# Seven products for eight in the q, kv, z and merge-gate projections of a hybrid decoder trunk

## The chip, the core and the metric

The kernel runs on one core of one Trainium2 chip. The metric is the device time of one execution, in microseconds (us). TensorE (PE) multiplies, VectorE (DVE) and ScalarE (ACT) take results out of PSUM and do the elementwise work, GpSimd (POOL) issues stores and fills a few tables, SyncE (SP) issues nearly all loads. Each engine runs its own instructions in program order; semaphores order them against each other.

## What is computed

Two layers. In each, the input (512 prompt tokens and 8 x 8 sample tokens, 576 together, 1024 wide) is normalised and multiplied by one wide weight matrix; the columns feed three token mixers and three merge gates:

```python
h = rmsnorm(x, norm_g)
proj = h @ w_in                       # (576, 1024) @ (1024, 7712), fp32
lru_x, lru_z, nsa_q, nsa_kv, nsa_z, nsa_g, dn_qkv, dn_z, dn_a, dn_b, merge_g = split(proj)
out_lru = (rg_lru(conv(lru_x)) * silu(lru_z)) @ w_lru_out
out_nsa = ((g0 * o_cmp + g1 * o_slc + g2 * o_win) * silu(nsa_z)) @ w_nsa_out
out_dn  = (rmsnorm(gated_delta(dq, dk, dv)) * silu(dn_z)) @ w_dn_out
mg = sigmoid(merge_g)                 # three gates of 1024 columns
y = (mg[0] * out_lru + mg[1] * out_nsa + mg[2] * out_dn) @ w_out
x = x + y
```

The outputs are x after both layers and the new caches and states. Everything is fp32.

## The kernel before

**Dense units.** The wide projection is cut into chunks of 128 output columns, and the 576 tokens into two halves of 288. One chunk and one half are a unit: eight matmuls (one for each 128 of the 1024 inner columns) of weights 128x128 from `ring` and 288 tokens from `hT`, summed in one PSUM bank. The list `UNITS` holds all units of a layer in their order: the lru and DeltaNet inputs, q (4 chunks), kv (6), the z of attention (`nz`, 4) and of DeltaNet (`dz`, 4), and then for each branch in the order lru, DeltaNet, attention and for each of 8 chunks a merge-gate unit `mg` of eight matmuls followed by an output unit `ow` of four (weights from `owr`). At the end come the units of `w_out`. A unit uses PSUM bank 0 or 1 by turns, so unit u waits in `evicted(u - 2)` (L781) until unit u-2 has been taken out of its bank. Each unit is taken out by one engine named in the list: q by VectorE, kv, nz and dz by ScalarE; a gate becomes a tanh on ScalarE in `sg`, and VectorE multiplies it with the output unit and, for the second and third branch, adds to `mT`.

**Filling.** The dense units are a stream (`dense`, L785). TensorE's program goes through the three mixers (DeltaNet chunks with a triangular inverse by levels, attention over the prompt in 64 units and 71 slots, attention of the samples in four rounds k2 = 0 to 3 of two sequences), and between their steps `fill(n, end)` (L845) emits n matmuls of the stream, not past unit `end`; `dense_to` (L851) emits all up to a unit. So dense matmuls cover the latency of the mixers' steps. For each step the program notes in `began` how many units had been finished. VectorE and ScalarE call `take_before(step, n)` before they wait for a step of TensorE: they then take out their units finished before that step. What a unit's eviction waits for holds up everything behind it on its engine.

**Weights.** A slot of `ring` holds two chunks (1 MB); there are two slots, and slot n is loaded by `weights(n)` (L535) when slot n-2 has been used up. A layer has 31 slots: 0 to 9 lru and DeltaNet inputs, 10 and 11 q, 12 to 14 kv, 15 and 16 nz, 17 and 18 dz, 19 to 22, 23 to 26 and 27 to 30 the gates of the three branches. `out_weights(n)` (L554) does the same for `owr` with two chunks each, 12 loads a layer. SyncE's program is one list in fixed order, and an entry that waits holds all behind it. Around the attention it is:

```python
                cached_keys(0)
                window_keys(0)
                cached_values(0)
                window_values(0)
                for g in (22, 23, 24):
                    weights(l * NS + g)
                    out_weights(l * NO + g - 19)
```

and in each of the rounds k2 = 0, 1, 2 of the samples: wait until the keys of round k2 have been transposed, `cached_keys(k2 + 1)`, wait for `s_pv` (the values of round k2 used, L638), `cached_values(k2 + 1)`, the windows, and then `weights(25 + k2)` (L642) and `out_weights(6 + k2)`. `cached_keys` and `cached_values` are 16 loads each, one for each page, whose address comes out of the page table. Each round's TensorE program ends in `fill(6, end)` (L1378), the transpose `s_ot`, and `dense_to(end)` (L1382).

Of the kernel before, what the change touches and what calls it, by code (L numbers as in the profile page):

```python
# [20 lines left out]
P = 128  # L21
# [35 lines left out]
def layout(parts):  # L57
# [13 lines left out]
    ("ident", P), ("eps", 1), ("pairs", P), ("fold", NSM), ("sum", 32), ("sum2", 32), ("spread", P), ("cos", T), ("sin", T),  # L71
    ("poolz", NPB + 4 * (PAGES - 1)), ("poolp", 4 * KV * NCB), ("hmask", KV),
    ("U", P), ("R", P), ("Um", P), ("Us", P), ("Rs", P), ("Ums", P), ("lev", 7 * P),
    ("causal", 4 * P), ("cmask", 4 * NCB), ("cvalid", 4), ("rsum", P), ("sel", 4 * P), ("gmask", NG),
    ("newm", 4 * T_S), ("winm", DEC_SEQ), ("bmask", DEC_BATCH), ("pairm", 2), ("blkno", NSEL),
# [3 lines left out]
NFIRST = CON["sum"][0]  # L79

# [57 lines left out]
NARENA = 29056  # L138
# [49 lines left out]
def turned(j):  # L188
# [5 lines left out]

UNITS = ([("sm", 0, 0, "V"), ("lx", 0, 0, "V"), ("lx", 1, 0, "V"), ("lx", 2, 0, "V"),
          ("sm", 0, 1, "V"), ("lx", 0, 1, "V"), ("lx", 1, 1, "V"), ("lx", 2, 1, "V"), ("lx", 3, 0, "V"), ("lx", 3, 1, "V")]
         + [(kind, c, h, who) for kind, n, who in (("lz", 4, "A"), ("dc", 12, "A"), ("q", 4, "V"), ("kv", 6, "A"),
                                                   ("nz", 4, "A"), ("dz", 4, "A")) for c in range(n) for h in range(2)]
         + [(kind, 8 * br + j, h, who) for br in (0, 2, 1) for j in range(8) for h in range(2)
            for kind, who in (("mg", "A"), ("ow", "V"))]  # L200
# [8 lines left out]
U_H0, SM_END = 4, LAST[("sm", 0)]  # L209
RING, OWR = 2, 2  # L210
# [3 lines left out]
OW_OF = {8 * br + j: (4 * i + j // GT, j % GT) for i, br in enumerate((0, 2, 1)) for j in range(8)}  # L214
PARTS = [4 if kind in ("q", "nz") else 1 for kind, _ in SLOTS]
NS, NO = len(SLOTS), 12


def slot_done(g):

    kind, c = SLOTS[g % NS]
    return g // NS * N_ALL + LAST[(kind, c + GT - 1)]


def ow_done(o):
    return o // NO * N_ALL + LAST[("ow", 8 * (0, 2, 1)[o % NO // 4] + GT * (o % 4) + GT - 1)]
# [12 lines left out]
def ow_landed(o):  # L239
    return 16 * sum(2 if m % NO >= 8 else 1 for m in range(o + 1) if m % OWR == o % OWR)  # L240


def first_col(kind, c):
    return {"lx": C_LX, "lz": C_LZ, "dc": C_DQKV, "dz": C_DZ, "kv": C_KV, "mg": C_MG}[kind] + c * P

# [12 lines left out]
def chained(eng, done):  # L258
# [11 lines left out]
XR_IN = [16 * 6, 16 * 7]  # L270
KV_OUT = 16 * (1 + 2 * (NTILE - 1) + 1 + DEC_BATCH)
# [10 lines left out]
b_vn b_vm b_sn dn_ok mg_ok v_chain a_chain small_in sm_in ln_ok xr_in xs_out wo_in st_ok kvo_ok  # L282
# [12 lines left out]
    b_pe=7, b_so=1, b_vt=1, b_vn=1, b_vm=4, b_sn=4, dn_ok=1, mg_ok=32, small_in=96, sm_in=32, ln_ok=5, wo_in=32,  # L295
# [3 lines left out]
def hybrid_trunk(nc, dram, out):  # L299

    ctx = ExitStack()
    with ctx:
# [1387 lines left out]
        def _(dve):  # L1690
# [52 lines left out]
            for l in range(DEPTH):  # L1743
# [171 lines left out]
                for c in range(3, 12):  # L1915
                    mix(c)
# [348 lines left out]
```

## Time and profile before

| | |
|---|---|
| median of 3 runs | 1950.46 us (1946.57 to 1951.98) |
| profiled execution | 1951.2 us, its span 1949.4 us |
| mean granted TensorE clock | 0.990 |
| busy: PE / DVE / ACT / POOL | 1905.1 / 750.3 / 510.1 / 88.4 us |
| DMA | 167.75 MB, 86 GB/s in the mean |

The span is the time from the first to the last instruction. The profile records an fp32 matmul as two MATMUL entries, so a count of 8 in a row is four matmuls. Rows of a timeline give start, duration, engine, line, operation and operands, and in brackets the idle time just before and who ended it. SPq is SyncE's queue: its rows are the issuing of DMAs.

### The profile page before, as it was taken

What the parts mean: (1) busy time and instruction counts of PE and PEld (TensorE: products, weight loads), DVE (VectorE), ACT (ScalarE), POOL (GpSimd) and SP (SyncE); (2) the same over time, 40 slices, a digit from 0 to 9 for tenths busy, and PEclk for the clock granted to TensorE, in tenths of its full rate; (3) what the DMA queues carried; (4) which work ended last, traced back from release to release, by engine and by line L of the source; (5) the groups of instructions that cost most, each with busy time, mean ns of one, the idle gap of its engine ahead of it and who ended that gap; (6) DMA issues with size and microseconds to landing.
All of it is one profiled execution on the core that took longest, in us unless ns stands there. A gap on an engine that the chain in (4) does not pass through costs nothing.

```text
span 1949.4 us, 29504 instructions
## 1 busy us (share of the span) xinstructions
PE 1905.1 (98%) x11822; PEld 1373.2 (70%) x11822; DVE 750.3 (38%) x1838; ACT 510.1 (26%) x1153; POOL 88.4 (5%) x132
## 2 busy tenths in 40 slices
PE   7999999999899999999999999999999999999999
PEld 5777788885655677777467777888756556777763
DVE  2549333313555343311125574342244544333110
ACT  3142302014366321100112332121134662111000
POOL 0000201011200000000000011010111000000000
PEclk9999999989999999999999999999899999999999
DMA  7222301112411155344042141020224112553501
GB/s 251 79 65 67 90 24 28 40 49 91 150 56 33 53 161 175 112 133 124 1 160 82 44 113 44 23 45 28 64 77 156 44 33 84 163 163 90 199 12 38
DMA packets 183007, 167.75 MB, mean 86 GB/s; under 512 B 48656, under 2 KB 174018, under 8 KB 182294
## 3 DMA queue, kind: packets, MB, share of 16 engines
q1 hardware_dynamic: 178644, 147.79, 25.1%
q0 software_dynamic: 4064, 18.03, 2.5%
q8 instruction: 93, 1.52, 0.3%
q14 instruction: 44, 0.36, 0.1%
q10 hardware_dynamic: 162, 0.05, 0.0%
HBM read 151.34 MB, written 21.71 MB: 89 GB/s over the span
## 4 chain that ended last, share of the span: by engine, by line
PE 93%; DVE 3%; ACT 2%; issue 1%; DMA 0%; ACTq 0%; DVEq 0%
PE PS L837 64%; PE PS L777 6%; PE PS L1208 2%; PE PS L1221 2%; PE PS L1039 2%; PE PS L1057 1%; PE PS L1059 1%; PE PS L1277 1%; PE PS L1128 1%; PE PS L943 1%; PE PS L1150 1%; PE PS L1362 1%; PE PS L1287 1%; PE PS L1071 1%; PE PS L883 1%
## 5 line engine op out<-in xcount | busy, mean ns | idle before, releaser
L837 PE MATMUL PS<-hT,ring 128*128 128x288 f32 x3968 | 1057.9, 412 | 8.2 <-DVE arena L1925 3.7
L837 PEld LDWEIGHTS PS<-hT,ring 128*128 128x128 f32 x3968 | 730.1, 191 | 223.4 <-issue 28.6
L837 PE MATMUL PS<-zs,owr 128*128 128x288 f32 x768 | 212.4, 415 | 10.4 <-DVE arena L1805 7.4
L837 PEld LDWEIGHTS PS<-zs,owr 128*128 128x128 f32 x768 | 144.7, 193 | 53.6 <-DVE arena L1805 8.3
L777 PEld LDWEIGHTS PS<-con,arena 128*128 128x128 f32 (+5 forms) x934 | 107.2, 139 | 70.6 <-issue 44.4
L777 PE MATMUL PS<-con,arena 128*128 128x128 f32 (+5 forms) x934 | 143.6, 279 | 13.0 <-DMA arena<-in_nsa_k_norm 11.3
L837 PE MATMUL PS<-arena 128*128 128x512 f32 (+1 forms) x320 | 124.8, 593 | 2.1 <-issue 2.1
L1466 ACT ACTIVATE sg<-PS 128x288 f32<-128x288 f32 x96 | 38.7, 403 | 301.3 <-PE PS L837 301.3
L1809 DVE SCALAR_TENSOR_TENSOR mpr<-sg,PS 128x288 f32<-128x288 f32 x64 | 29.1, 454 | 208.7 <-PE PS L837 206.1
L837 PEld LDWEIGHTS PS<-arena 128*128 128x128 f32 (+1 forms) x320 | 52.7, 179 | 71.1 <-issue 70.9
L1769 DVE SCALAR_TENSOR_TENSOR arena<-arena,par 128x512 f32<-128x512 f32 x192 | 99.5, 518 | 6.8
L2118 DVE CUSTOM_DVE_ANT_0 PS<-PS,con 128x128 f32<-128x128 f32 (+3 forms) x128 | 61.9, 506 | 67.9 <-PE PS L1208 67.8
L1628 ACT ACTIVATE arena<-PS,sm 128x128 f32<-128x128 f32 (+3 forms) x128 | 66.9, 525 | 75.6 <-DVE sm L2118 70.0
L1701 DVE TENSOR_TENSOR arena<-arena,PS 128x512 f32<-128x512 f32 (+3 forms) x70 | 43.5, 622 | 79.9 <-PE PS L1059 49.6
L1619 ACT ACTIVATE arena<-arena,sm 128x128 f32<-128x128 f32 (+3 forms) x128 | 64.7, 552 | 24.4 <-DVE sm L1695 24.4
L1695 DVE TENSOR_TENSOR arena<-PS,con 128x512 f32<-128x512 f32 (+3 forms) x66 | 39.8, 636 | 67.0 <-PE PS L1039 48.6
L1221 PE MATMUL PS<-arena 128*64 128x256 f32 x320 | 51.8, 404 | 3.0 <-DVE zs L1695 3.0
L1208 PE MATMUL PS<-arena 64*128 64x128 f32 (+3 forms) x256 | 51.8, 482 | 1.8 <-ACT arena L1628 1.8
L1817 DVE SCALAR_TENSOR_TENSOR arena<-PS,arena 128x512 f32<-128x512 f32 x18 | 12.5, 692 | 103.9 <-PE PS L837 97.2
L1059 PE MATMUL PS<-arena 64*64 64x64 f32 (+1 forms) x816 | 51.2, 218 | 0.0
L1057 PE MATMUL PS<-arena 64*64 64x64 f32 (+1 forms) x800 | 51.2, 221 | 0.0
L1057 PEld LDWEIGHTS PS<-arena 64*64 64x64 f32 x800 | 41.2, 134 | 10.8 <-DVE arena L1695 9.2
(283 smaller groups left out, 1693.3 us busy)
## 6 DMA issues: line engine op xcount, KB each, us to landing
ring<-in_w_in SPq DMA_DIRECT2D x54, 1024.0 KB, 5.3
arena<-in_cache_nsa_kv SPq DMA_DIRECT2D x128, 192.0 KB, 2.7
ring<-in_w_in SPq DMA_DIRECT2D x32, 256.0 KB, 3.8
arena<-in_state_nsa_win SPq DMA_DIRECT2D x32, 256.0 KB, 3.4
arena<-in_cache_nsa_kv SPq DMA_DIRECT2D x128, 64.0 KB, 1.8
arena<-in_w_out SPq DMA_DIRECT2D x4, 2048.0 KB, 9.8
out_win_sample<-in_state_nsa_win POOLq DMA_DIRECT2D x2, 4032.0 KB, 22.6
arena<-in_x_prompt SPq DMA_DIRECT2D x8, 512.0 KB, 8.6
```

The lines of the kernel that those rows point to most:

```text
L777: return nc.tensor.transpose(dst, src, ident[0:src.shape[0], 0:src.shape[0]])
L837: ins = mm(to, w, x, start=start, stop=stop, skip_group_check=True)
L1057: mm(new[0][m], Y[m, h, m], blocks(w[m], sz, 0), start=True, stop=True)
L1059: ins = mm(new[1][m], w[m, m], blocks(Y[m, h], sz, 1), start=True, stop=True)
L1208: mm(PS[:, 4 + g, 0:q0 + P], qk7[m, r, q0:q0 + P], qk7[m, 5 + br, 0:q0 + P], start=True, stop=True).then_inc(s["a_s"], 1)
L1221: ins = mm(PS[g * HD:(g + 1) * HD, 7, rp * 2 * P:(rp + 1) * 2 * P], ktok[:, kb, col:col + HD], pTring[j % 2][:, g * 2 * P:(g + 1) * 2 * P] ...
L1619: A(p, p, ACT.Copy, scale=sm8[:, 7, u % 8:u % 8 + 1]).then_inc(s["a_n"], 1)
L1628: A(pring[slot % PRING][:, 0:width], PS[:, 4 + slot % 2, 0:width], ACT.Exp, scale=-1.0, bias=sm8[:, 0, k:k + 1], accum_out=sm8[:, 1, k:k + ...
L1695: return V.tensor_tensor(dst, a, b, ALU.mult)
L1701: return V.tensor_tensor(dst, a, b, ALU.subtract)
L1769: ins = stt(out=d, in0=e, scalar=w(j), in1=d, op0=ALU.mult, op1=ALU.add)
L2118: V.tensor_tensor_reduce(out=raw, in0=raw, in1=C("causal")[:, 3 * P - q0:4 * P], scale=-1.0, scalar=-NEG, op0=ALU.add, op1=ALU.min, accum_ ...
```

## The change

Two neighbouring chunks and the two halves of the tokens form a 2 x 2 block product with the two halves of the inner dimension. The change computes it, for q, kv, nz, dz and mg, from seven products of four matmuls each (Strassen's scheme in the form with shared sums) where there were four units of eight. The order is "1627543"; 2 is accumulated in the bank of 1, and 3 in the bank of 5. Products 1 and 2 are taken out by ScalarE, the other five by VectorE with an add or a subtraction that chains through `sg` (four places now). VectorE forms the sums of weights in `ring` and `ws` (four operations of 128x512 for each pair, `weight_sums` after product 5 of the pair before, and `weight_sum` after product 6), and once in each layer three sums of tokens in `tt` and one in `hT` (each 128x1152). Gates in three of the four places become tanh in a second operation of ScalarE.

The rest follows from the room and the order: `owr` holds single chunks (24 loads a layer); a branch is four pairs of 7 gate products and 4 output units; the last seven products run ahead of the branch's end (`AHEAD`); the constants are loaded in parts (the attention's table and cos and sin now during DeltaNet's last step, behind a wait for `b_vm` and ahead of `weights(20)`); page loads wait for `qk_ok` as well.

```diff
+PRODUCTS = "1627543"
+MERGE_ORDER = [(0, 0), (1, 1), (1, 0), (0, 1)]
+def products(kind, c):
+    return [(kind, c, n, "A" if n in "12" else "V") for n in PRODUCTS]
...
+         + [unit_ for kind, n in (("q", 4), ("kv", 6), ("nz", 4), ("dz", 4)) for c in range(0, n, 2) for unit_ in products(kind, c)]
+         + [unit_ for br in (0, 2, 1) for j in range(0, 8, 2)
+            for unit_ in products("mg", 8 * br + j) + [("ow", 8 * br + j + t, h, "V") for t, h in MERGE_ORDER]]
...
+            return {"1": (quarter(n, 0, 0), B11), "2": (quarter(n, 0, 1), B21), "3": (quarter(n, 0, 0), B22),
+                    "4": (quarter(n, 1, 1), T4), "5": (quarter(n, 1, 0), B12), "6": (S2, T2), "7": (S3, T3)}[which]
...  SyncE
                 weights(l * NS + 19)
+                sp.wait_ge(s["b_vm"], past["b_vm"] + DN_H)
+                sp.dma_start(con[:, CON_DN:CON_DN + CON_ROT - CON_ATT], dram["con"][:, CON_ATT:CON_ROT]).then_inc(s["con_in"], 16)
+                sp.dma_start(arena[:, ROT0:ROT0 + NCON - CON_ROT], dram["con"][:, CON_ROT:]).then_inc(s["con_in"], 16)
                 weights(l * NS + 20)
                 weights(l * NS + 21)
                 out_weights(l * NO + 2)
-                sp.wait_ge(s["st_ok"], past["st_ok"] + 1)
+                out_weights(l * NO + 3)
+                sp.wait_ge(s["b_out"], l * 32 + 32)
                 sp.wait_ge(s["dn_ok"], past["dn_ok"] + 1)
+                sp.wait_ge(s["qk_ok"], past["qk_ok"] + 2)
                 cached_keys(0)
...
                     weights(l * NS + 25 + k2)
-                    out_weights(l * NO + 6 + k2)
+                    for o in range(2):
+                        out_weights(l * NO + 10 + 2 * k2 + o)
...  TensorE
+                        if h == "1":
+                            pe.wait_ge(ring_in[g % RING], landed(g))
+                        elif h == "6":
+                            pe.wait_ge(s["sum_ok"], summed(l, k, "S2" if k else "first"))
+                        elif h == "3":
+                            pe.wait_ge(s["sum_ok"], summed(l, k, "S4"))
...
-                        fill(spread(120, (N_SLOT + 1) // 2, slot // 2), u0 + U_MG2)
+                        fill(spread(120, (N_SLOT + 1) // 2, slot // 2), u0 + U_MG2 + AHEAD)
...
-                    end = u0 + U_MG2 + 8 * (k2 + 1)
+                    end = u0 + U_MG2 + U_PAIR * (k2 + 1) + AHEAD
...  VectorE
+                def weight_sums(l_, k):
+                    n = l_ * NS + SLOT_OF[PAIRS[k]][0]
+                    dve.wait_ge(ring_in[n % RING], landed(n))
+                    sub(S3, quarter(n, 0, 0), quarter(n, 1, 0)).then_inc(s["sum_ok"], 1)
+                    add(quarter(n, 1, 0), quarter(n, 1, 0), quarter(n, 1, 1)).then_inc(s["sum_ok"], 1)
+                    dve.wait_ge(s["sum_ok"], summed(l_, k, "S2" if k else "first") - 1)
+                    sub(S2, quarter(n, 1, 0), quarter(n, 0, 0)).then_inc(s["sum_ok"], 1)
+                def weight_sum(l_, k):
+                    n = l_ * NS + SLOT_OF[PAIRS[k]][0]
+                    dve.wait_ge(s["sum_ok"], summed(l_, k, "S2"))
+                    sub(quarter(n, 0, 0), quarter(n, 0, 1), S2).then_inc(s["sum_ok"], 1)
...
+                            if h == "6":
+                                dve.wait_ge(s["pa"], taken(u, "A"))
+                                dve.wait_ge(s["pv"], taken(u, "V"))
+                                add(sg[:, 1], ps, sg[:, 0]).then_inc(s["pv"], 1)
+                                weight_sum(u // N_ALL, k)
+                                continue
+                            ins.then_inc(s["pv"], 1)
+                            if h == "5" and k + 1 < len(PAIRS):
+                                weight_sums(u // N_ALL, k + 1)
...
                 for c in range(3, 12):
+                    if c == 11:
+                        weight_sums(l, 0)
                     mix(c)
+                dve.wait_ge(s["pj"], u0 + U_Q)
+                sub(B12, B12, B11).then_inc(s["sum_ok"], 1)
```

## Rows read from the trace of the kernel before

**Rows 1.** The page: busy time and share of the span of each engine.
```profile
PE 1905.1 (98%) x11822; PEld 1373.2 (70%) x11822; DVE 750.3 (38%) x1838; ACT 510.1 (26%) x1153; POOL 88.4 (5%) x132
```
**Rows 2.** The page: the chain that ended last, shares by engine.
```profile
PE 93%; DVE 3%; ACT 2%; issue 1%; DMA 0%; ACTq 0%; DVEq 0%
```
**Rows 3.** The same chain in time: start, us, what (the layer's dense tail).
```profile
818.05 97.97 PE PS L837 x404
```
**Rows 4.** Groups of instructions by form: count, busy us and mean ns, idle before.
```profile
L837 PE MATMUL PS<-hT,ring 128*128 128x288 f32 x3968 | 1057.9, 412 | 8.2 <-DVE arena L1925 3.7 <-DVE arena L1793 2.3 <-ACT sg L1466 2.2
L1701 DVE TENSOR_TENSOR arena<-arena,PS 128x512 f32<-128x512 f32 x54 | 37.1, 687 | 39.9 <-PE PS L1059 39.9
L1809 DVE SCALAR_TENSOR_TENSOR mpr<-sg,PS 128x288 f32<-128x288 f32 x64 | 29.1, 454 | 208.7 <-PE PS L837 206.1 <-ACT sg L1466 2.3
L1836 DVE SCALAR_TENSOR_TENSOR arena<-arena,PS 128x1152 f32<-128x1152 f32 x8 | 10.8, 1354 | 6.8 <-PE PS L883 6.8
```
**Rows 5.** Timeline of SP's queue where attention begins, layer 0.
```profile
511.70 18.42 SPq L592 DMA_DIRECT2D arena<-in_cache_nsa_kv  x16
530.16 0.98 SPq L600 DMA_DIRECT2D arena<-in_state_nsa_win  x1
531.92 17.33 SPq L597 DMA_DIRECT2D arena<-in_cache_nsa_kv  x16
549.78 0.51 SPq L552 DMA_DIRECT2D ring<-in_w_in  x1
```
**Rows 6.** The load issued at 549.78: time to landing.
```profile
DMA to landing us min/median/max: 6.5/6.5/6.5
```
**Rows 7.** Timeline, all engines: the second cos/sin add, and slots 4 to 6.
```profile
507.36 2.56 DVE L1698 TENSOR_TENSOR arena<-arena 128x2304 f32<-128x2304 f32 x1
527.34 0.49 PE L1208 MATMUL PS<-arena 64*128 64x128 f32 x4
527.86 0.30 DVE L2118 CUSTOM_DVE_ANT_0 PS<-PS,con 128x128 f32<-128x128 f32 x1
529.99 0.49 PE L1208 MATMUL PS<-arena 64*128 64x128 f32 x4
```
**Rows 8.** Timeline of SP's queue in the samples' rounds 0 and 1, layer 0.
```profile
700.52 17.38 SPq L597 DMA_DIRECT2D arena<-in_cache_nsa_kv  x16
717.95 1.83 SPq L603 DMA_DIRECT2D arena<-in_state_nsa_win  x2
719.82 0.51 SPq L552 DMA_DIRECT2D ring<-in_w_in  x1
720.37 0.58 SPq L568 DMA_DIRECT2D owr<-in_w_dn_out  x1
```
**Rows 9.** The ring load issued at 719.82: time to landing.
```profile
DMA to landing us min/median/max: 7.5/7.5/7.5
```
**Rows 10.** Timeline of PE from the end of round 0 into round 1.
```profile
699.29 0.48 PE L1376 MATMUL PS<-arena 64*128 64x128 f32 x2
702.72 0.27 PE L777 MATMUL PS<-con,arena 128*128 128x128 f32 x1
707.77 1.96 PE L1287 MATMUL PS<-arena,con 128*32 128x128 f32 x64
710.15 1.14 PE L837 MATMUL PS<-hT,ring 128*128 128x288 f32 x4
```
**Rows 11.** Windows: us, PE busy (instructions), PEclk, DMA share, GB/s.
```profile
495.00:498.00 3.00, 0.44 (x1) 0.66 0.00 0
498.00:503.00 5.00, 5.00 (x12) 0.52 0.01 3
503.00:510.00 7.00, 7.00 (x41) 1.00 0.32 75
```
**Rows 12.** Timeline: one level of DeltaNet's inverse.
```profile
248.21 1.15 PE L1039 MATMUL PS<-arena 64*64 64x64 f32 x32
248.94 1.29 DVE L1695 TENSOR_TENSOR arena<-PS,con 128x512 f32<-128x512 f32 x2 [1.09 <-PE PS L1039]
250.46 0.33 PE L1057 MATMUL PS<-arena 64*64 64x64 f32 x4
```
**Rows 13.** Timeline: the step from the DeltaNet input to its norms.
```profile
193.13 0.67 DVE L1919 COPY arena<-PS 27x512 f32<-27x512 f32 x1
196.82 1.47 PE L777 MATMUL PS<-con,cst 128*27 128x128 f32 x12
200.13 2.21 PE L837 MATMUL PS<-hT,ring 128*128 128x288 f32 x8 [1.84 <-DVE arena L1925]
```

More of the change, by code:

```diff
@@ L209 @@
 U_H0, SM_END = 4, LAST[("sm", 0)]
+AHEAD = len(PRODUCTS)
+U_PAIR = AHEAD + len(MERGE_ORDER)
 RING, OWR = 2, 2
@@ L239, in ow_landed, with summed, merged @@
 def ow_landed(o):
-    return 16 * sum(2 if m % NO >= 8 else 1 for m in range(o + 1) if m % OWR == o % OWR)
+    return 16 * sum(2 if m % NO >= 16 else 1 for m in range(o + 1) if m % OWR == o % OWR)
 def first_col(kind, c):
     return {"lx": C_LX, "lz": C_LZ, "dc": C_DQKV, "dz": C_DZ, "kv": C_KV, "mg": C_MG}[kind] + c * P
+def summed(l, k, which):
+    return l * NSUM + {"first": 6, "S2": 7 + 4 * k, "S4": 8 + 4 * k}[which]
+def merged(n):
+    return sum(1 for u in range(n) if UNITS[u % N_ALL][0] == "ow" and UNITS[u % N_ALL][1] >= 8)
 def spread(total, n, i):
@@ L473, in hh, with quarter, factors @@
             return ap[:, h * HALF:(h + 1) * HALF]
+        B11, B12, B21, B22 = (hT[:, 4 * k:4 * k + 4, h * HALF:(h + 1) * HALF] for k in range(2) for h in range(2))
+        T2, T3, T4 = (tt[:, k] for k in range(3))
+        S2, S3 = ws[:, 0], ws[:, 1]
+        def quarter(n, t, k):
+            return ring[:, n % RING, 4 * k:4 * k + 4, t * P:(t + 1) * P]
+        def factors(n, which):
+            return {"1": (quarter(n, 0, 0), B11), "2": (quarter(n, 0, 1), B21), "3": (quarter(n, 0, 0), B22),
+                    "4": (quarter(n, 1, 1), T4), "5": (quarter(n, 1, 0), B12), "6": (S2, T2), "7": (S3, T3)}[which]
         def parameter_rows(queue, l):
@@ L642, in _ @@
                     weights(l * NS + 25 + k2)
-                    out_weights(l * NO + 6 + k2)
+                    for o in range(2):
+                        out_weights(l * NO + 10 + 2 * k2 + o)
                 sp.wait_ge(s["s_pv"], past["s_pv"] + DEC_BATCH // 2)
@@ L1433, in take_to @@
                     for u in range(gone[0], end):
+                        gate = UNITS[(u - 2) % N_ALL]
+                        if gate[0] == "mg" and gate[2] in "543":
+                            act.wait_ge(s["pv"], taken(u - 1, "V"))
+                            place = {"5": 3, "4": 2, "3": 1}[gate[2]]
+                            A(sg[:, place], sg[:, place], ACT.Tanh, scale=0.5).then_inc(s["th_ok"], 1)
                         kind, c, h, who = UNITS[u % N_ALL]
@@ L1804, in take_to @@
+                            place = PLACE[(j % 2, h)]
+                            if place:
+                                pair = (0, 2, 1).index(br) * 4 + j // 2
+                                dve.wait_ge(s["th_ok"], u // N_ALL * 36 + 3 * pair + 4 - place)
+                            else:
+                                dve.wait_ge(s["pa"], taken(u, "A"))
+                            dst, gate = hh(mT[:, j], h), sg[:, place]
                             if br == 0:
-                                ins = stt(out=dst, in0=sg[:, i % 2], scalar=1.0, in1=ps, op0=ALU.add, op1=ALU.mult)
+                                ins = stt(out=dst, in0=gate, scalar=1.0, in1=ps, op0=ALU.add, op1=ALU.mult)
```

172 lines of the change are left out of this document (105 added, 67 removed).

## The prediction

> **What bounds the kernel now.** I read the page's busy row first: TensorE is busy 98% of the span, VectorE 38%, ScalarE 26% [rows 1]. The chain that ended last is 93% TensorE [rows 2], so what counts is TensorE's matmul time and any wait put into its program. The groups by form give 8.2 us of idle time before the ring matmuls in the whole run [rows 4]: `fill` covers nearly every latency. In the dense tail 404 records, that is 202 matmuls, take 97.97 us [rows 3], so a dense matmul costs 0.485 us. (The group's mean of 412 ns is of overlapping records and not the pace.) The last thing to read is not TensorE at all: SyncE's queue around the attention, because the change lets VectorE wait for weight loads. There 16 page loads take 17 to 18 us to issue, and a ring load stands behind 32 of them at the start of attention [rows 5] and behind 16 in a round of the samples [rows 8].
>
> **The matmuls removed.** A pair of chunks took 4 units x 8 = 32 matmuls and takes 7 x 4 = 28. A layer has 2 (q) + 3 (kv) + 2 (nz) + 2 (dz) + 12 (mg) = 21 pairs, two layers 42, so 42 x 4 = 168 matmuls go, at 0.485 us [rows 3]: -81.5 us. Most leave from `dense_to` stretches, which are pure matmul time: counting fills, 44 of the 84 of a layer leave the tail and 16 the four rounds. 24 leave the end of the prompt's attention, where slots 64 to 70 lose the 14 matmuls of their fills; what those covered (turns, copies of 0.69 us by the 128x512 group of [rows 4], values) shows then. I take 3 us a layer, between 0 and the full 6.8 us: +6.
>
> **VectorE's own work.** For each pair it gains four sums of 128x512 at 0.687 us and five evictions of 128x288 at about 0.454 us [rows 4], 5.0 us, against some 1.8 us that it loses for q; for each layer four token sums at 1.35 us. With some 200 us more it is at 50%, no bound. In the dense tail a pair and its output units are 44 matmuls, 21.3 us, while VectorE needs 2.8 (sums) + 2.3 + 4 x 0.9 (multiply and add) = 8.7 us. The tightest spot is product 5: eviction and three sums are 0.45 + 2.1 = 2.5 us, then 4 is taken at 0.45, so 3.0 us after 5 ended; TensorE needs that bank only two units, 3.88 us, after. The tail runs at full pace.
> Inside the mixers it matters where a sum falls. In a level of the inverse VectorE starts its first mask 0.73 us after the matmuls begin and is done with it at about 249.6, while TensorE needs it at 250.46 [rows 12]: 0.8 us of slack. An eviction (0.45) or product 6 with its sum (1.15, of which part falls into the 1.09 us of idle time) fits; product 5 (2.5 us) overruns by about 1 us when it comes there. Nine product 5s fall into DeltaNet and the norms of a layer and three into the prompt's attention. I take 7 us a layer, between 0 and 12 x 2.1 = 25: +14.
> At the start of q, `weight_sums(l, 0)` (2.1 us, of which 1.4 meet idle time) and the token sum in `hT` (1.35 us) come before the copy at 193.13 [rows 13], and TensorE's first 16 filling matmuls now need product 6 taken, which is behind them. Product 7 then starts at about 197.3 and not at 194.9, and the restart at 200.13 moves by 2.5 us (0 to 5): +5 for both layers. The other three token sums fall into a 16.75 us idle time of VectorE before ScalarE's exponentials and cost nothing; without that cover they would cost 4 us a layer.
>
> **The wait at the start of attention.** `weight_sums(k + 1)` sits behind product 5 of pair k and makes VectorE wait until the next slot has landed. I counted the stream's matmuls at each step. Units are now shorter, and slots are used up earlier in the step order: before, gates start at matmul 288 after U_Q, now at 252. Product 5 of the third gate pair (slot 21) is matmul 360, the last of the fill at attention slot 4. VectorE takes it with `take_before("a_s", 5)` and then waits for slot 22. In the trace before, slot 4's scores start at 527.34 and VectorE works on them at 527.86 [rows 7]. But slot 22 stays in SyncE's list behind both lots of page loads. They may start after `qk_ok`, which the second add gives at 509.92 [rows 7], so at about 510.3 for 511.70; the ring load was issued 38.1 us after the first page [rows 5] and needs 6.5 us to land [rows 6]: 554.9. Three sums, 2.1 us, make 557.0. VectorE's chain stands 29 us; behind it on VectorE are the row maxima of slots 4 and 5, ScalarE's exponentials wait for these, TensorE for those, with no more than three filling matmuls to spare. One of the 29 would be lost to lag anyway: 28 us a layer, +56 (50 to 60).
>
> **The wait in the rounds of the samples.** With `AHEAD` and single-chunk `owr`, round k2 uses slot 24 + k2: 28 gate matmuls whose product 5 is the 36th of the round's 44. Before s_pv a round fills 32, after it 6, so product 5 is done within `fill(6, end)`, and VectorE takes it ahead of `s_ot` and waits for slot 25 + k2. SyncE issues that load only after `s_pv` of the same round and all 16 value loads: s_pv's last matmul is at 699.29 [rows 10], the value loads start at 700.52, the ring load goes out at 719.82 [rows 8] and lands 7.5 us later [rows 9], at 727.3. The `owr` chunks of the next round are issued at 720.4 and later and would hold TensorE as long. TensorE meanwhile does the transpose at 702.72, six dense matmuls where there were ten (so L1287 at 705.8 for 707.77 [rows 10]), the pooling and four transposes, and stops at 708.2 before the output unit whose bank waits for product 4. It goes on at 727.3 + 2.1 (sums) + 0.5 (the two z products) + 0.5 (eviction) = 730.4. That is 22.3 us in each of three transitions (the fourth round has no page loads ahead of its slot): 67 us a layer, +134 (120 to 145).
> The Trainium skill says in "DMA: Bandwidth & Descriptors", section "Anatomy of one DMA", that DMA engines do not wait on semaphores, and that any wait happens on the issuing sequencer before dispatch. By that rule the ring load can't overtake the page loads that wait for `s_pv`, and the trace agrees: it goes out at 719.82, after them. Were it otherwise, the load would be in flight by round 0's start and the sum would be 134 us less.
>
> **The clock after a wait.** After an idle time of 3.7 us the granted clock is 0.52, that is 1.2 GHz, in 498 to 503, and 1.0 (2.4 GHz) again from 503 on [rows 11]; some 5.3 us of work at half speed lose 2.6 us. Eight waits of over 20 us: 8 x 2.6 = +21 (0, if the step after a wait is bound by other engines, to 43, if the slow stretch is twice as long).
> The Trainium skill ("TensorE: Matmul & The Clock Gate", "What's actually happening") calls the throttled state the default and lets activity release it, so by the page every one of the eight waits would be followed by a stretch at 1.2 GHz. The trace agrees in its one place; without the rule the sum would be 21 us less.
>
> **The tables loaded late.** SyncE waits for `b_vm`, at about 451, then issues some 1.5 MB of constants and slot 20 behind them. Product 5 of the first gate pair is taken at about 459, and slot 20 lands at about 464 by the pace of the other loads. TensorE has eight matmuls and two sets of square sums before it needs VectorE: 1.5 us a layer (0 to 6), +3.
>
> **Sum.** 1951.2 - 81.5 + 6 + 14 + 5 + 56 + 134 + 21 + 3 = 2108.7 us on the profiled execution's time (1951.2, 0.7 above the median of the runs shown): 2108 us.
>
> **The rivals.**
> (1) Faster: the loads are in time after all. It decides in the eight waits: the gain of 81.5 less the small terms of 28 leaves 53 us, so each wait would have to be below 6.7 us for the kernel to gain, where I count 22 and 28. With none the time is 1951.2 - 81.5 + 28 = 1898 us. For it: VectorE is 38% busy, and the steps may fall so that product 5 is taken later than I count. Against it: the program order, where even a later eviction stands before the next round's copies. 9%.
> (2) Only one of the two kinds of wait is real, or both are half as long, because page loads are issued faster when TensorE's steps don't contend: 1960 to 2050 us. Against it: 17.2 to 18.4 us for every lot of 16 in the trace. 7%.
> (3) The units of four matmuls do not run at 0.485 us, because each hand-over between ScalarE and VectorE in a pair (1 before 6, 6 before 7, 5 before 4) costs time: at 1 to 2 us for each of 42 pairs 2150 to 2190 us. Against it: 1.94 us of matmuls in each unit against 0.45 us for an eviction. 8%.
> That the change doesn't do what it says would show in the count of matmuls; it is in (1) to (3), since the diff leaves no other number than 28 for a pair.
>
> **How the numbers follow.** My forecast holds 76%, with 2050 to 2150 from the bounds of the terms (all low ends: 1951.2 - 81.5 + 50 + 120 = 2040; all high ends, 2183, is unlikely together). The range 2045 to 2150 holds somewhat over 8 in 10 with the upper part of (2). Within 0.3% (6 us, what a measurement can tell from no change) lies a sliver between (1) and (2), 1%; faster 9%; slower 90%.
>
> **What would show it.** Right: the ring matmuls' idle time rises from 8.2 us to over 150; VectorE's 128x512 subtraction into `ws` shows idle times of 20 to 28 us ended by a DMA, four in each layer; the time from one round's pooling to the next is 58 to 60 us where it is 38; PE's busy share falls below 92%; the tail is 148 matmuls in about 72 us; PEclk is near 0.5 for some us behind each wait. Wrong: these waits are absent or ended by something else, the tail's pace is above 0.5 us a matmul, or the levels of the inverse take over 6.5 us.

## The result, and the profile after

The changed kernel takes 2090.7 us (median of four runs, 2088.1 to 2094.7) against 1950.7 us: a ratio of 1.0723, 95% interval 1.0700 to 1.0747. It is slower by 140 us, although it does 168 matmuls less. The forecast was 2108 us with a range of 2045 to 2150.

The page of the profiled run (2090.35 us, span 2088.5) shows it in four places: busy times, the row of TensorE's busy tenths and of the granted clock in 40 slices, the chain that ended last, and the costliest groups (line, engine, operation, count; busy and mean; idle time before and who ended it).

```profile
PE 1842.8 (88%) x11486; PEld 1323.4 (63%) x11486; DVE 946.0 (45%) x2208; ACT 515.9 (25%) x1161; POOL 91.5 (4%) x133
...
PE   7999999998499955599999999999984998655999
...
PEclk9999999989799987899999999999997999887999
...
PE 75%; DVE 10%; SPq 7%; issue 4%; DMA 3%; ACT 1%; ACTq 0%; DVEq 0%
...
L920 PE MATMUL PS<-hT,ring 128*128 128x288 f32 x2624 | 692.3, 411 | 6.4 <-DVE arena L2057 3.7
...
L920 PE MATMUL PS<-zs,owr 128*128 128x288 f32 x768 | 215.6, 424 | 126.2 <-DVE sg L1786 126.2
...
L1786 DVE TENSOR_TENSOR ws<-ring 128x512 f32<-128x512 f32 x84 | 58.1, 691 | 201.8 <-DMA ring<-in_w_in 200.3
```

Against [rows 1] there are 336 records fewer, 11822 to 11486, so 168 matmuls (a matmul has two records). TensorE's share fell from 98% to 88%, and the chain, once 93% TensorE [rows 2], now has 7% of SyncE's queue and 3% of DMA in it. The last two rows are the mechanism: VectorE stood 200 us in front of its weight sums (line 1786, `sub` into `ws`), waiting for a weight load, and TensorE stood 126 us in front of output units whose release comes behind those sums. TensorE's busy digits drop in two places of each layer, the start of attention and the rounds of the samples.

The list of waits gives both kinds with their number and longest case (us in total, times, longest), first TensorE's, then VectorE's:

```profile
PE PS L920 <- DVE sg L1786: 126.2, 6, 21.8
PE PS L1292 <- ACT arena L1713: 60.0, 8, 29.2
PE PS L920 <- DVE sg L1783: 14.5, 4, 5.6
...
DVE ws L1786 <- DMA ring<-in_w_in: 200.3, 10, 27.2
```

Two of the eight waits for ScalarE's exponential (line 1713) are the 29 us at the start of attention, one in each layer; the six waits of 21 us are the rounds. The four waits of 14.5 us in the third line have nothing to do with late loads: they come back when the loads are in time (e3_both), and the account of the small terms takes them up. The timeline of the start of attention in layer 0 (start, duration, in brackets the idle time before), first SyncE's queue, then VectorE, then TensorE:

```profile
520.05 17.25 SPq L650 DMA_DIRECT2D arena<-in_cache_nsa_kv  x16
...
538.55 17.17 SPq L655 DMA_DIRECT2D arena<-in_cache_nsa_kv  x16
...
556.24 0.51 SPq L610 DMA_DIRECT2D ring<-in_w_in  x1
...
534.52 0.46 DVE L1783 TENSOR_TENSOR sg<-PS,sg 128x288 f32<-128x288 f32 x1 [0.35 <-PE PS L920]
561.95 0.69 DVE L1786 TENSOR_TENSOR ws<-ring 128x512 f32<-128x512 f32 x1 [26.98 <-DMA ring<-in_w_in]
562.56 0.69 DVE L1783 TENSOR_TENSOR ring<-ring 128x512 f32<-128x512 f32 x1
563.28 0.69 DVE L1786 TENSOR_TENSOR ws<-ring 128x512 f32<-128x512 f32 x1
563.89 0.29 DVE L2251 CUSTOM_DVE_ANT_0 PS<-PS,con 128x128 f32<-128x128 f32 x1
...
535.44 1.62 PE L920 MATMUL PS<-tt,ring 128*128 128x288 f32 x6
566.02 0.80 PE L1292 MATMUL PS<-arena 64*128 64x128 f32 x4 [28.96 <-ACT arena L1713]
```

At 534.52 VectorE takes product 5 of slot 21. The load of slot 22 goes out at 556.24, behind the 32 page loads, as it did before [rows 5], and VectorE sums at 561.95. The row maximum of the attention (line 2251) stands behind three sums, and TensorE's next scores come at 566.02. The same in the first transition of the rounds, SyncE, VectorE, TensorE:

```profile
729.86 17.22 SPq L655 DMA_DIRECT2D arena<-in_cache_nsa_kv  x16
747.12 0.99 SPq L661 DMA_DIRECT2D arena<-in_state_nsa_win  x2
748.16 0.51 SPq L610 DMA_DIRECT2D ring<-in_w_in  x1
...
731.29 0.46 DVE L1783 TENSOR_TENSOR sg<-PS,sg 128x288 f32<-128x288 f32 x1 [1.01 <-PE PS L920]
755.55 0.69 DVE L1786 TENSOR_TENSOR ws<-ring 128x512 f32<-128x512 f32 x1 [23.80 <-DMA ring<-in_w_in]
...
728.63 0.48 PE L1460 MATMUL PS<-arena 64*128 64x128 f32 x2
...
737.06 0.66 PE L849 MATMUL PS<-con,arena 128*128 128x128 f32 x4
758.49 2.29 PE L920 MATMUL PS<-zs,owr 128*128 128x288 f32 x4 [20.77 <-DVE sg L1786]
```

The s_pv step (line 1460) ends at 729.1, and SyncE starts the 16 value loads 0.75 us later; the ring load stands behind them. The score steps of the four rounds start at 706.96, 767.03, 828.26 and 887.33, so the periods are 60.1, 61.2 and 59.1 us, where they were 38.35. (Each wait falls behind the pooling of its round, so by the poolings the first period is still 36.75 us.)

### The profile page after: what moved, and what is told of

It reads as the page before. It is cut to its first block, busy times and chain, and to the rows that moved or that the text cites. A ratio compares the mean times of both kernels' runs of the same rounds, so it can differ in the third digit from the quotient of the medians.

```text
span 2088.5 us, 29550 instructions
## 1 busy us (share of the span) xinstructions
PE 1842.8 (88%) x11486; PEld 1323.4 (63%) x11486; DVE 946.0 (45%) x2208; ACT 515.9 (25%) x1161; POOL 91.5 (4%) x133
## 4 chain that ended last, share of the span: by engine, by line
PE 75%; DVE 10%; SPq 7%; issue 4%; DMA 3%; ACT 1%; ACTq 0%; DVEq 0%
PE PS L920 49%; PE PS L849 5%; SPq L643 3%; DVE arena L1854 3%; DMA ring<-in_w_in 3%; SPq L655 3%; PE PS L1292 2%; PE PS L1305 2%; PE PS L1140 1%; PE PS L1122 1%; DVE arena L1780 1%; PE PS L1142 1%; PE PS L1361 1%; PE PS L1211 1%; PE PS L1026 1%
## 5 line engine op out<-in xcount | busy, mean ns | idle before, releaser
L920 PE MATMUL PS<-hT,ring 128*128 128x288 f32 x2624 | 692.3, 411 | 6.4 <-DVE arena L2057 3.7
L920 PEld LDWEIGHTS PS<-hT,ring 128*128 128x128 f32 x2624 | 488.4, 191 | 143.9 <-issue 11.7
L920 PE MATMUL PS<-zs,owr 128*128 128x288 f32 x768 | 215.6, 424 | 126.2 <-DVE sg L1786 126.2
L920 PE MATMUL PS<-tt,ws 128*128 128x288 f32 x672 | 190.4, 415 | 11.8 <-DVE sg L1910 4.4
L920 PEld LDWEIGHTS PS<-tt,ws 128*128 128x128 f32 x672 | 120.7, 190 | 51.9 <-DVE sg L1910 8.0
L1786 DVE TENSOR_TENSOR ws<-ring 128x512 f32<-128x512 f32 x84 | 58.1, 691 | 201.8 <-DMA ring<-in_w_in 200.3
L1783 DVE TENSOR_TENSOR sg<-PS,sg 128x288 f32<-128x288 f32 x132 | 60.3, 457 | 134.6 <-PE PS L920 132.6
L920 PE MATMUL PS<-tt,ring 128*128 128x288 f32 x336 | 103.6, 443 | 11.3 <-DVE sg L1783 11.3
L920 PEld LDWEIGHTS PS<-tt,ring 128*128 128x128 f32 x336 | 65.4, 205 | 32.4 <-DVE sg L1783 12.2
L1292 PEld LDWEIGHTS PS<-arena 64*128 64x128 f32 x256 | 20.1, 193 | 85.9 <-ACT arena L1713 67.8
L1786 DVE TENSOR_TENSOR arena<-arena,PS 128x512 f32<-128x512 f32 (+3 forms) x70 | 43.4, 622 | 59.0 <-PE PS L1142 36.7
L1780 DVE TENSOR_TENSOR arena<-arena 128x2304 f32<-128x2304 f32 (+3 forms) x24 | 39.7, 1656 | 58.1 <-ACT arena L1594 22.2
```

The source lines that it names most:

```text
L920: ins = mm(to, w, x, start=start, stop=stop, skip_group_check=True)
L1292: mm(PS[:, 4 + g, 0:q0 + P], qk7[m, r, q0:q0 + P], qk7[m, 5 + br, 0:q0 + P], start=True, stop=True).then_inc(s["a_s"], 1)
L1780: return V.tensor_tensor(dst, a, b, ALU.mult)
L1783: return V.tensor_tensor(dst, a, b, ALU.add)
L1786: return V.tensor_tensor(dst, a, b, ALU.subtract)
```

## The experiments

Theory A: the loss is a place in SyncE's list. The weight sums are early consumers of the next slot, VectorE waits for it in program order, and all that stands behind on VectorE waits too; eight such waits cost 186 us and some time at the low clock behind them. Rival B: the seven products themselves (sums, hand-overs between ScalarE and VectorE, units of four matmuls) hold the mixers, and the late load only comes last.

The kernel before was measured again beside each series of runs (1948.4 us for e1 to e3, 1947.5 for e4 to e7, 1950.6 for e8 to e10), and the ratios are to these. Differences between runs are of medians, so one between two series carries some 2 us of doubt.

**One load earlier, at the start of attention (e1_first_load).** The change is in SyncE's program; `weights(22)` needs slot 20 done and goes out at once, with the two out chunks 4 and 5 behind it.

```diff
+                weights(l * NS + 22)
+                for o in range(2):
+                    out_weights(l * NO + 4 + o)
                 cached_keys(0)
                 window_keys(0)
                 cached_values(0)
                 window_values(0)
-                for g in (22, 23, 24):
+                for g in (23, 24):
```

> Edit: at the start of attention SyncE issues the load of slot 22 and the out chunks 4 and 5 ahead of the 32 page loads; nothing else moves. My theory (the two waits of 29 us at the start of attention are only the place of that load in SyncE's list): VectorE's first weight sum after slot 4 finds its weights landed, the two waits of 28.96 us go, 2090 - 60 = 2030 us, or 2022 if the slow clock behind each wait goes too; range 2020 to 2036. Rival (the sums themselves or the hand-overs of the seven products hold the attention, and the load only happens to come last): TensorE then stands at the next thing, the kernel stays above 2065. Second rival: the wait moves to slot 23, which is still behind the pages: a new wait of VectorE on the ring at slot 32, 2040 to 2065.

It took 2034.5 us (ratio to before 1.0448, 1.0417 to 1.0478), 56 us less than the changed kernel. The waits for the exponential fell from 60.0 to 5.6 us, the six of the rounds stayed:

```profile
PE PS L923 <- DVE sg L1789: 128.1, 6, 22.6
...
PE PS L1295 <- ACT arena L1716: 5.6, 8, 1.9
```

No wait moved to slot 23. A holds; B, above 2065, falls for this part.

**The same load halfway (e1_halfway).** `weights(22)` and the two out chunks between the page keys and the page values.

> Edit: the same load, but between the 16 loads of page keys and the 16 of page values, so 18.2 us earlier than in the changed kernel instead of 36. My theory: the wait shrinks by that much, from 29 to about 10.5 us in each layer, 2090 - 2 x 18.3 = 2054 us (2048 to 2060). Rival (a threshold and not a length: whatever comes late enough costs the same): 2085 to 2090. Rival that the sums hold the attention: above 2065.

2055.7 us (1.0557, 1.0527 to 1.0586), 35 us less than the changed kernel. The waits for the exponential sum up to 25.7 us with a longest of 12.5 us. Advancing the load by 18 us shortens the longest wait by 17, and advancing it by 36 us takes the wait away: the price is the length of the delay and no threshold.

**The loads of the rounds earlier (e2_rounds).**

```diff
                 for k2 in range(DEC_BATCH // 2):
+                    weights(l * NS + 25 + k2)
                     if k2 < DEC_BATCH // 2 - 1:
                         sp.wait_ge(s["s_t"], past["s_t"] + 6 * (k2 + 1))
                         cached_keys(k2 + 1)
...
+                    for o in range(2):
+                        out_weights(l * NO + 10 + 2 * k2 + o)
+                    if k2 < DEC_BATCH // 2 - 1:
                         sp.wait_ge(s["s_pv"], past["s_pv"] + k2 + 1)
                         cached_values(k2 + 1)
...
-                    weights(l * NS + 25 + k2)
-                    for o in range(2):
-                        out_weights(l * NO + 10 + 2 * k2 + o)
```

> Edit: in the rounds of the samples SyncE issues slot 25 + k2 at the start of the round and the two out chunks between the page keys and the wait for s_pv; the start of attention is as in the changed kernel. My theory: the six waits of 20.8 us go, the period of a round falls from 60 us to about 38, 2090 - 126 = 1964 us, or 1950 with the slow clock behind each of six waits; range 1945 to 1968. Rival (SyncE's own issue time, 17.3 us for each lot of 16 page loads, some 39 us in a round, holds the rounds anyway): the periods stay above 42 us and the time above 1990. Rival (the sums or hand-overs are the cost): above 2040.

1951.9 us (1.0021, 1.0007 to 1.0035), 138.8 us less than the changed kernel and level with the kernel before. The six waits of 126.2 us are gone from the list; 12.6 us more than they held went with them, 2.1 us for each wait. The rule of the Trainium skill that the prediction used ("DMA: Bandwidth & Descriptors", section "Anatomy of one DMA") is that a semaphore wait happens on the issuing sequencer. This run agrees with it: the same load, the same bytes, another place in the list of the queue that issues it, and the waits go. The edit takes the load out from behind the wait for `s_pv` and from behind the issuing of the page loads at once, so it does not part the two.

**Both (e3_both).** The two edits together.

> Both edits. My theory: all eight waits go and the saved matmuls show: 2090 - 186 = 1904 us, less up to 20 us of slow clock behind the waits: 1885 to 1906, so 45 to 65 us faster than the kernel before, where rival (1) of the prediction, loads in time, gave 1898. Rival (3) of the prediction (units of four matmuls and their hand-overs cost time everywhere): above 1950, no gain over the kernel before.

1895.5 us (0.9735, 0.9715 to 0.9756): 2.65% faster than the kernel before, 53 us by the 1948.4 of its own series. Its page (busy row, clock row), TensorE's waits, and from the timeline the start of the last round's pooling:

```profile
PE 1824.8 (96%) x11486; PEld 1310.4 (69%) x11486; DVE 945.6 (50%) x2208; ACT 516.1 (27%) x1161; POOL 91.8 (5%) x133
...
PEclk9999999998999999999999999999999999999999
```

```profile
PE PS L924 <- DVE sg L1787: 14.5, 4, 5.6
...
PE PS L1296 <- ACT arena L1717: 5.6, 8, 1.9
...
PE PS L1375 <- DMA arena<-in_cache_nsa_kv: 3.0, 2, 1.7
```

```profile
780.40 1.96 PE L1375 MATMUL PS<-arena,con 128*32 128x128 f32 x64 [1.34 <-DMA arena<-in_cache_nsa_kv]
```

No wait for a ring load is left. TensorE is busy for 1824.8 us with the same 11486 records for which it took 1842.8 in the changed kernel: 18 us of busy time came from the lower clock, and of the clock row's sevens and eights one eight is left. The poolings start at 668.77, 705.51, 742.25 and 780.40: periods of 36.74, 36.74 and 38.15 us, and the last one holds the wait for the pages above. SyncE's lots of a round (17.2 + 1.0 + 1.1 + 17.4 + 1.0 + 0.5 = 38.2 us) are by now longer than the round.

**What the sums cost (e4_narrow_weight_sums, e6_narrow_token_sums).** The saved matmuls alone would give 1950.7 - 81.5 = 1869.2; e3_both is 26.3 above that (28.6 by the 1948.4 of its own series).

```diff
+            def few(ap):
+                return ap[:, :, 0:4]
...
-                    sub(S3, quarter(n, 0, 0), quarter(n, 1, 0)).then_inc(s["sum_ok"], 1)
+                    sub(few(S3), few(quarter(n, 0, 0)), few(quarter(n, 1, 0))).then_inc(s["sum_ok"], 1)
```

and so on for the other three weight sums. The sums work on 4 of the 128 columns, so most of each is left out and the products are of other weights; e6 leaves out most of the token sums as well (4 of 288 columns). Only the times of the two are of use.

> On e3_both: VectorE's four weight sums of each pair work on 4 of 128 columns of each block, so their 2.75 us a pair become some 0.3 us; everything else, evictions and waits included, stays. Left out: most of the weight sums, so the products are of other weights. e3_both is 26.6 us above the kernel before less the saved matmuls; by like places of both traces that is per layer 1.8 us at the start of q, 1.0 in the levels of the inverse, 1.7 in DeltaNet's states, 2.7 in the norms, 1.9 in the prompt's attention and 2.3 in the rounds. My theory (the second VectorE term of the prediction, +14: the sums overrun VectorE's slack inside the mixers): 1895.5 - 12 = 1883 us, range 1879 to 1888. Rival (the small terms come from evictions that fall at other places and from shorter units, not from the sums): 1891 to 1896.

> On e4_narrow_weight_sums: VectorE's four token sums of each layer work on 4 of 288 columns too. Left out: most of the token sums besides the weight sums. My theory (one of the four, 1.35 us, stands on the path at the start of q, the others lie in idle time): 1.0 to 1.4 us less in each layer than e4_narrow_weight_sums, -2.5 us. Rival (all four are on the path): -10 us. Rival (hidden): no change.

The narrow weight sums took 1887.0 us (0.9681, 0.9652 to 0.9710): 8.5 us less than e3_both (10.5 by the ratios), where I had expected 12, inside the range of 1879 to 1888 and outside the rival's. Narrow token sums as well took 1882.7 us (0.9666, 0.9639 to 0.9693): another 4.3 us, not 2.5. With these intervals that is a tendency; the start of DeltaNet, at 222.3 us with full and 220.6 with narrow token sums (222.8 in e3_both, 221.0 before), puts 1.7 us in each layer at the start of q, which is most of it. Some 13 us remain with nearly all sums gone; they are for the most part the uncovered slots (4) and what the small terms below name (some 9).

**Sums at another point of the pair (e5_later_sums).** On e3_both:

```diff
-                            if h == "5" and k + 1 < len(PAIRS):
+                            if h == ("3" if merge else "5") and k + 1 < len(PAIRS):
```

> On e3_both: for the merge gates VectorE makes the next pair's three sums after product 3, the last of the pair, and not after product 5; four output units (7.8 us of TensorE) and product 1 then stand between the sums and the product that needs them. My theory: the hand-over 5 to 4 loses its 2.1 us of sums, which helps where a mixer waits for VectorE too, by at most 1.5 us a layer: 1893 us (1891 to 1896). Rival (product 3's eviction is followed sooner by work of the mixer on VectorE, so the sums only move into another gap): 1895 to 1899.

1896.7 us (0.9744, 0.9714 to 0.9774): no difference from e3_both that the intervals would show. The expected gain of 2.5 us did not come; the median lies above my range of 1891 to 1896 and in the rival's of 1895 to 1899, which holds e3_both too. The hand-over 5 to 4 is not on the path in the gates, as the prediction's estimate of 3.0 us against 3.88 had it.

**Sums on GpSimd (e7_sums_on_gpsimd).** On e3_both, from the fourth gate pair on; the four operations are the same, in a loop of GpSimd's program:

```diff
+                    pool.wait_ge(s["pj"], u5 + 1)
+                    pool.wait_ge(ring_in[n % RING], landed(n))
+                    tp(S3, quarter(n, 0, 0), quarter(n, 1, 0), ALU.subtract).then_inc(s["sum_ok"], 1)
```

> On e3_both: from the fourth gate pair on, nine of the 21 pairs of a layer, GpSimd makes all four weight sums at the same points of the stream, with waits of its own; VectorE keeps the evictions. GpSimd's 128x1024 multiply took 1904 ns, so a 128x512 sum is estimated at 1.0 us against 0.69. My theory: TensorE needs the sums only after 9.7 us of other units, so the slower engine is hidden, and VectorE is relieved in the prompt's attention and the rounds: 1 to 2 us less in each layer, 1892 us (1890 to 1896). Rival (GpSimd and VectorE slow each other): VectorE's 128x288 evictions above 0.50 us in the tail where they are 0.457, and 1897 or more.

1892.4 us (0.9721, 0.9686 to 0.9757), 3 us less than e3_both by the medians, within the intervals of both. A sum takes GpSimd longer than the 1.0 us I had estimated, and VectorE's evictions don't slow down. The groups of GpSimd over the run and of VectorE in the tail:

```profile
L849 POOL TENSOR_TENSOR ws<-ring 128x512 f32<-128x512 f32 x18 | 22.8, 1267 | 226.4 <-PE PS L940 211.9 <-issue 14.5
...
L1803 DVE TENSOR_TENSOR sg<-PS,sg 128x288 f32<-128x288 f32 x12 | 5.5, 458 | 28.0 <-PE PS L940 28.0
```

**Another engine in front of the late load (e8_gpsimd_sums_old_order).** The same loop of GpSimd, but SyncE's order as in the changed kernel.

> The changed kernel with SyncE's order as it was (2090.7 us), but GpSimd makes the four weight sums from the fourth gate pair on, as in e7_sums_on_gpsimd. The load of slot 22 still comes 36 us late; only the engine that stands in front of it is another, with no other work behind it. My theory (the price of the late load is what is queued on VectorE behind the wait): at the start of attention TensorE needs the sums only 20 stream matmuls later, and the next thing that is late is out chunk 4, needed near slot 12 and landed at about 562: 12 us of wait in each layer in place of 29. In the rounds the out chunks of the next round are issued behind the same page loads and hold TensorE within 1 us as long as before: 20 us in each transition stay. 2090 - 34 = 2056 us, range 2045 to 2066, and TensorE's wait there is for a DMA into owr and not for VectorE. Rival (what is late is the weights themselves, whoever sums them): 2085 to 2092. Rival (VectorE's wait is the whole of it, in the rounds too): 1905 to 1930.

2066.4 us (1.0604, 1.0575 to 1.0633), 24 us less than the changed kernel and 10 more than I had worked out, a point just outside my range. The waits are TensorE's own now, for out chunks that are issued behind the same pages, and GpSimd waits for the ring in VectorE's place:

```profile
PE PS L936 <- DMA owr<-in_w_dn_out: 118.3, 6, 20.2
PE PS L936 <- DMA owr<-in_w_lru_out: 41.9, 2, 20.9
...
POOL ws L845 <- DMA ring<-in_w_in: 297.9, 8, 38.4
```

In TensorE's timeline, layer 0:

```profile
563.55 2.26 PE L936 MATMUL PS<-zs,owr 128*128 128x288 f32 x4 [20.94 <-DMA owr<-in_w_lru_out]
```

The kind of wait and the 20 us in the rounds are as expected. At the start of attention the wait is 20.9 us and not 12: I had put the need of chunk 4 near slot 12, 12 us ahead of a landing at 562 and so at about 550, and TensorE is there at 542.6. Of the 24 us, 16 are these two waits (20.9 for 29.0) and 8 the six of the rounds (118.3 for 126.2). So relieving VectorE is worth 24 us, and moving the loads 195: the late list of loads has more than one consumer, and whichever is asked first shows the wait.

**SyncE in the rounds (e9_windows_on_scalar, e10_best).** ScalarE's queue issues the round's window loads:

```diff
+                    if k2 < DEC_BATCH // 2 - 1:
+                        windows(k2 + 1, 0, "wk_in")
                     take_before("s_sg", k2 + 1)
```

and the two value windows at the start of the next round, behind ScalarE's wait for s_pv; SyncE issues them no more.

> On e3_both: ScalarE's queue issues the four window loads of a round (two of 0.5 us behind its copy of the last keys, two at the next round's start) in place of SyncE, which in e3_both is busy for 38.2 of a round's 36.7 to 38.5 us. My theory (SyncE's issue time is the bound of the rounds in e3_both, by little): the periods become 36.0 to 36.5 us, 1 to 2.5 us less in each layer, 1892 us (1890 to 1895). Rival (ScalarE's chain in the round is as tight, 2 us of issues delay its exponentials): 1896 to 1904.

1891.3 us (0.9702, 0.9680 to 0.9723). The poolings start at 665.38, 702.13, 738.90 and 775.68: all three periods are 36.75 to 36.78 us, and the wait for pages is gone. So SyncE had been the bound of the last period only. TensorE is busy for 36.2 us of each period, and the rest is a wait of 0.55 us for VectorE: the floor is 36.75 and not the 36.0 to 36.5 I had expected. That is 1.4 us a layer, and 2.8 of the 4.2 us between the medians; the intervals of e9 and e3_both overlap.

> e3_both with both: weight sums of the last nine pairs of a layer on GpSimd, window loads on ScalarE's queue. Sum of the two: 1889 us (1886 to 1893), some 60 us below the kernel before. Rival (both edits act on the same slack of the rounds): 1892.

1889.1 us (0.9692, 0.9670 to 0.9715, five runs): with both edits on e3_both the kernel is 3.1% faster than the kernel before, at a TensorE share of 97%:

```profile
PE 1822.1 (97%) x11486; PEld 1309.0 (69%) x11486; DVE 912.8 (48%) x2136; ACT 516.2 (27%) x1161; POOL 182.2 (10%) x205
```

## Why the prediction was right, step by step

The mechanism was right, and the waits, which are nearly all of the loss, had the right place and nearly the right size. That the total came within 17 us is in part luck, since among the small terms too much in four is made up by one that was missing.

| step | predicted, us | measured, us | from |
|---|---|---|---|
| matmuls removed | -81.5 | -81.5 | 336 records; tail 154 matmuls in 74.71 us, 0.485 each |
| uncovered slots 64 to 70, both layers | +6 | +4 | last value product to first pooling: 25.6 to 15.9 us, where 11.6 are saved matmuls |
| sums inside mixers | +14 | +8.5 | e3_both less e4, all weight sums (1 of it at the start of q) |
| start of q | +5 | +3.6 | start of DeltaNet 221.0 to 222.8 us (e3_both), twice; the restart alone, 200.13 to 201.75, gives 3.2 |
| tables late | +3 | 0 to +1 | VectorE waits 0.67 us for slot 20 |
| not seen: rounds, others | 0 | +9 to +10 | the rest of 26.3; of it rounds about 5, a longer wait before attention 3.9 |
| wait at the start of attention | +56 | +54.4 | 60.0 less 5.6 |
| wait in the rounds | +134 | +126.2 | the list of waits |
| clock behind the waits | +21 | +14.6 | a remainder: 2090.7 - 1895.5 - 54.4 - 126.2 |

The three lower rows are the loss: 195 us, of 211 predicted. The upper ones below the matmuls, predicted at 28 us together, are measured at 26.3, with four parts smaller than I had them and one that I had left out; that the sums are alike is chance.

Two numbers of the prediction do not follow from its own terms. All its high ends add up to 2203 us and not to 2183 (1869.7 + 13.6 + 50 + 10 + 60 + 145 + 43 + 12). And 44 matmuls gone from a tail of 202 leave 158, where its list of signs has 148; measured are 154. One sign was put wrongly: the idle time in front of the ring matmuls did not rise from 8.2 to over 150 us. It is 6.4 us, and the waits stand in front of the output units' matmuls (126.2 us) and the attention's scores (60.0 us), where the prediction's own working has TensorE stop.

**The matmuls.** The tail in the chain in order of time, for which [rows 3] is the row of before, and a part of it in TensorE's timeline:

```profile
912.70 74.71 PE PS L920 x308
```

```profile
915.45 7.92 PE L920 MATMUL PS<-zs,owr 128*128 128x288 f32 x32
923.21 2.10 PE L920 MATMUL PS<-hT,ring 128*128 128x288 f32 x8
925.15 2.10 PE L920 MATMUL PS<-tt,ws 128*128 128x288 f32 x8
...
936.79 7.92 PE L920 MATMUL PS<-zs,owr 128*128 128x288 f32 x32
```

From one pair's output units to the next pair's are 21.34 us for 44 matmuls, 0.485 each, with ScalarE and VectorE taking units by turns. That ends rival (3) for the tail, and its 2150 us and more for the whole: units of four matmuls run at the old pace there. A small part of it is true elsewhere, as the small terms show.

**The attention.** Predicted was a stand of VectorE of 29 us, three sums included, and a loss of 28. It stood 26.98 and then made the sums until 563.9, 28.9 us in all; TensorE stood 28.96. The places were less exact: SyncE started the pages at 520.05 and not at 510.3, 9.8 us later, and product 5 was taken 7 us later than I had it. The load then went out 36.2 us after the first page (38.1 before) and landed in 5.7 us (6.5 before), so the errors cancel, which is luck.

**The rounds.** I had 22.3 us for each wait; the six are 20.8 to 21.8. The chain was as foretold (last s_pv matmul + 1.23 us, 16 loads, window loads, ring load, 7.4 us to land, 2.9 us to the restart for 3.1). The term was oversized by 1.3 us a wait, mostly because I took the window loads between value loads and ring load from [rows 8] at 1.83 us, and they take 0.99.

**The clock.** The granted clock in stretches of the changed kernel (columns as in [rows 11]: busy times, clock, DMA share, GB/s):

```profile
560.00:566.00 6.00, 0.00 (x0) 0.00 (x0) 3.38 (x11) 0.95 (x5) 0.00 (x0) 0.50 0.54 152
566.00:570.00 4.00, 3.98 (x13) 2.43 (x14) 1.72 (x9) 2.59 (x9) 0.00 (x0) 0.50 0.00 0
571.00:572.00 1.00, 1.00 (x7) 0.71 (x7) 0.19 (x1) 0.00 (x0) 0.00 (x0) 0.50 0.00 0
572.00:573.00 1.00, 1.00 (x10) 0.91 (x9) 0.49 (x5) 0.80 (x5) 0.00 (x0) 0.98 0.00 0
...
762.00:763.00 1.00, 1.00 (x5) 0.75 (x4) 0.00 (x0) 0.59 (x2) 0.00 (x0) 0.50 0.00 0
763.00:764.00 1.00, 1.00 (x6) 0.61 (x5) 0.59 (x1) 0.00 (x0) 0.00 (x0) 0.91 0.00 0
```

TensorE starts again at 566.02 and at 758.49. In these two places it works for 6 and 5 us at 0.50, which is 1.2 GHz, and is at 2.4 GHz from then on. Busy time grew by 18.0 us in all, and the end moved by 14.6; that is what is left when the waits are taken off, so it holds all else that differs, such as the 3.0 us of waits for pages that only e3_both has. In the rounds a wait cost 2.1 us beyond its length (e2_rounds), close to the predicted 2.6; at the start of attention 0.9 (e1_first_load: 56.2 us gained for 54.4 us of waits; e2_rounds less e3_both gives 56.4), where the scores, maxima and exponentials that follow are paced by other engines too; that this is the reason wasn't tried.

**The small terms.** The levels of the inverse lost 1.1 us a layer and the norms and token transposes 2.7, the prompt's attention up to slot 64 another 1.9 (like places of the kernel before and of e3_both, layer 0). DeltaNet's state products (32 matmuls of 16 columns) seemed to lose 1.5, but that stretch took 8.3 to 11.3 us in kernels with the same code there, 9.50 and 11.21 in the two layers of the kernel before: this is scatter and not the change.

What I had left out is, first, that a unit of four matmuls covers less. Before attention VectorE has 8.5 us of cos and sin arithmetic in front of the next unit that it must take out, and TensorE can't run further ahead than its two banks. The kernel before, then e3_both:

```profile
497.56 4.21 PE L837 MATMUL PS<-zs,owr 128*128 128x288 f32 x8 [3.69 <-DVE arena L1805]
503.32 4.21 PE L924 MATMUL PS<-tt,ring 128*128 128x288 f32 x8 [5.64 <-DVE sg L1787]
```

The wait grew by 1.95 us, the time of four matmuls, in each layer. It is 5.64 us in e4, e5, e6 and e10 as well, with full sums or narrow ones, so it isn't the sums; with the 1.6 us at the start of q it makes the 14.5 us in the list of waits. Second, a round shortened by four matmuls gives back 1.6 and not 1.94 us: TensorE waits 0.55 us in it for VectorE to take an output unit (line 1914), where it waited 0.22 for ScalarE. Third, SyncE's 38.2 us of issues come to the surface once the round is below them. Together that is some 9 us.

**The rivals.** Rival (1), loads in time, was put at 1898 us. It did not happen, but e3_both makes its condition true and took 1895.5 us: the arithmetic of what the change would be worth without the waits held to 3 us. Rival (2), half the waits, has no support: lots of 16 pages took 17.2 us as before.

## What to carry to other kernels

An edit that lets an engine read a buffer earlier than its old consumer did (here VectorE, for its sums, after product 5 of the pair before, with two products and in the gates four output units still ahead of TensorE's first use) moves the deadline of that buffer's load, so look where the load stands in the issuing queue and what it stands behind, not how long it takes. If the early reader also serves other work in program order, the whole delay lands on that work; here a saving of 81.5 us became a loss of 140, and moving some of SyncE's lines up, with no change to any transfer, made it a gain of 53 to 55. After that, add up the issues of a queue over one period of the loop: they were 38.2 us here against a period of 36.7, so the next gain of that kind was 1.4 us a layer. And where a unit of work is halved, the cover that a fixed number of units in flight gives is halved too: here 1.95 us a layer at one place where VectorE is busy for 8.5 us.

## What the runs showed of the hardware that I had not expected

- GpSimd took 1267 ns for a 128x512 fp32 subtraction (VectorE 687), against an estimate of 1.0 us from its 128x1024 multiply in 1904 ns; VectorE's 128x288 evictions beside it stayed at 458 ns.
- The stretch of 32 matmuls of 16 columns, with a new 128x128 weight load for each, varied between 8.3 and 11.3 us over the profiled runs and their two layers, while the dense tail took 74.70 or 74.71 us in each of the runs with the new products where it was read. The cause is open.
- SyncE's page loads, each with a register load for its page number, cost about 1.08 us a piece (mostly 17.2 us for 16, from 16.7 to 18.7), with TensorE busy or standing (17.25 and 17.17 us at the start of attention in the changed kernel, where it stands through most of the second lot).
